# Loads of the mixing stage moved into the merged stage, in buffers laid in the experts' ring; gated heads first

### What does this kernel compute?

```
def _layer(x, S0, past_k, past_v, ...):
    xn = _rms(x, norm1_w)
    zq, zk, zv, hq, hf, hi, hg = _split_proj(xn, w_in)
    ...
    o_da = (_rms(o_da, subln_w) * (1.0 - lam_init)).reshape(B, T, DA_WIDTH)
    o_hg, S_new = _hgrn2(hq, hf, hi, hg, lb, S0, hg_norm_w)
    h = x + jnp.einsum("btc,cd->btd", jnp.concatenate([o_da, o_hg], axis=-1), w_out)
    y = h + _hier_moe(_rms(h, norm2_w), w_rg, b_rg, w_re, b_re, w_gate, w_up, w_down)
    return y, ...
```

### What does the change do?

The staging buffers of `w_out`, the attention heads' rows (`mixA`) and the two input tiles (`xb`) stay where they were in the experts' ring, but the ring is now laid before the merged stage, and that stage's key and value buffers (`KT`, `K`, `Ss`, `Sn`, `V`) lie in it. In the last of its eight units SyncE issues the loads of the heads' rows and of the first two input tiles once the last keys are turned, and those of four blocks of `w_out` once the last scores are made. The blocks of `w_out` are taken in a new order, the gated heads' (4 to 7) first, and GpSimd makes both parts of the gated heads before it touches the attention heads; the first matmul waits for that part alone. Some small buffers of the routing move to places in `qbd` and `mixH`.

```diff
+WS_MIX = 4
+W_ORDER = tuple(range(HEADS, KD)) + tuple(range(HEADS))
...
+def mix_places(m):
+
+    wst = m.ring[:, UP:2 * UP].rearrange("p (c n) -> p c n", c=WS_MIX)
+    mixA = m.ring[:, 2 * UP:3 * UP].rearrange("p (h n) -> p h n", h=HEADS)
+    xb = m.ring[:, 3 * UP:3 * UP + 2 * D].rearrange("p (u d) -> p u d", u=2)
+    return wst, mixA, xb
...
+        ends = [0]
+        for n in (16 * PAGES * 32, KR * PG * 512, DB * 128, DB * 128, VR * PG * 512):
+            ends.append(ends[-1] + n)
+        KT, K, Ss, Sn, V = (m.ring[:, ends[i]:ends[i + 1]] for i in range(5))
...
+            def mix_ahead():
+
+                wst, mixA, xb = mix_places(m)
+                sp.wait_ge(kt_ready, DB * NPG)
+                for i, c in enumerate((slice(0, 256), slice(256, SEQ))):
+                    sp.dma_start(mixA[:, :, c], m.mix_rows[:, :, c].rearrange("h p n -> p h n")).then_inc(m.mix_in[i], 16)
+                for u in range(2):
+                    sp.dma_start(xb[:, u, :], a.x_prompt[0, u * 128:u * 128 + 128, :]).then_inc(m.rows_in[u], 16)
+                sp.wait_ge(scored, DB)
+                for i in range(WS_MIX):
+                    sp.dma_start(wst[:, i, :], out_rows(a, W_ORDER[i])).then_inc(m.wo_in[i], 16)
...
+                if n == DB - 1:
+                    mix_ahead()
                 h = n // 2
                 if n % 2:
                     sp.wait_ge(sn_step, h * DB + DB)
...
-            for k in range(KD):
-                if k >= WS:
-                    sp.wait_ge(w_split, k - WS + 1)
-                sp.dma_start(wst[:, k % WS, :], wo_d[:, k, :]).then_inc(wo_in[k % WS], 16)
-                if k == 2:
-                    load_x(0)
-            load_x(1)
+            for k in range(WS, KD):
+                sp.wait_ge(w_split, k - WS + 1)
+                sp.dma_start(wst[:, k % WS, :], out_rows(a, W_ORDER[k])).then_inc(wo_in[k % WS], 16)
...
                 pool.tensor_copy(hg, g).then_inc(mix_rounded, 1)
+                pool.wait_ge(mix_rounded, 2 * t + 1)
+                pool.tensor_tensor(ml[:, u, HEADS:KD, 0:n], g, hg, ALU.subtract).then_inc(mix_split, 1)
                 if t in (0, 2):
                     pool.wait_ge(mix_in[t // 2], 16)
                 pool.tensor_copy(ho, o).then_inc(mix_rounded, 1)
                 pool.wait_ge(mix_rounded, 2 * t + 2)
-                pool.tensor_tensor(ml[:, u, HEADS:KD, 0:n], g, hg, ALU.subtract).then_inc(mix_split, 1)
                 pool.tensor_tensor(ml[:, u, 0:HEADS, 0:n], o, ho, ALU.subtract).then_inc(mix_split, 1)
...
                     if b == 0:
-                        pe.wait_ge(mix_split, 2 * t + 2)
+                        pe.wait_ge(mix_split, 2 * t + (2 if t else 1))
...
-                    for k in range(KD):
+                    for n_k, k in enumerate(W_ORDER):
                         if t == 0 and b == 0:
-                            pe.wait_ge(w_split, k + 1)
+                            pe.wait_ge(w_split, n_k + 1)
+                            if n_k == HEADS:
+                                pe.wait_ge(mix_split, 2)
...
-            for i, c in enumerate((slice(0, 256), slice(256, SEQ))):
-                act.dma_start(mixA[:, :, c], m.mix_rows[:, :, c].rearrange("h p n -> p h n")).then_inc(mix_in[i], 16)
             load_ln_exp(nc, act)
             for k in range(KD):
                 act.wait_ge(wo_in[k % WS], (k // WS + 1) * 16)
-                act.activation(woh[:, k, :], wst[:, k % WS, :], ACT.Copy).then_inc(w_rounded, 1)
+                act.activation(woh[:, W_ORDER[k], :], wst[:, k % WS, :], ACT.Copy).then_inc(w_rounded, 1)
```

More of the change, by code:

```diff
@@ L125, in build @@
         m.z_stored, m.v_stored, m.mix_stored = (ctx.enter_context(nc.semaphore(n)) for n in ("z_stored", "v_stored", "mix_stored"))
+        m.wo_in = [ctx.enter_context(nc.semaphore(f"m_wo_in{c}")) for c in range(4)]
+        m.rows_in = [ctx.enter_context(nc.semaphore(f"m_x_in{c}")) for c in range(2)]
+        m.mix_in = [ctx.enter_context(nc.semaphore(f"m_mix_in{c}")) for c in range(2)]
         with ExitStack() as middle:
@@ L136, in build @@
                 attention_phase(nc, a, out, m)
-            heads_and_decode_phase(nc, a, out, m)
-        with ExitStack() as late:
+            late = middle
             sb = lambda n, s, dt=F32: late.enter_context(nc.sbuf_tensor(n, s, dt))
             m.ring = sb("ring", [128, RING * (UP + DOWN)])
+            heads_and_decode_phase(nc, a, out, m)
             m.slot_from = sb("slot_from", [128, SLOTS], I32)
@@ L151, in build, with out_rows @@
             moe_phase(nc, a, out, m)
+def mix_places(m):
[3 more added lines that the diff above has]
+    return wst, mixA, xb
+def out_rows(a, k):
+    return a.w_out[0, k * 128:k * 128 + 128, :]
 def scope(nc, ctx):
@@ L908, in heads_and_decode_phase @@
         sb, sem = scope(nc, ctx)
-        V = sb("d_V", [128, VR, PG, 512])
+        ends = [0]
+        for n in (16 * PAGES * 32, KR * PG * 512, DB * 128, DB * 128, VR * PG * 512):
+            ends.append(ends[-1] + n)
+        KT, K, Ss, Sn, V = (m.ring[:, ends[i]:ends[i + 1]] for i in range(5))
+        KT = KT.rearrange("p (c n k) -> p c n k", c=16, n=PAGES)
+        K = K.rearrange("p (r j e) -> p r j e", r=KR, j=PG)
+        Ss, Sn = (x.rearrange("p (b v) -> p b v", b=DB) for x in (Ss, Sn))
+        V = V.rearrange("p (r j e) -> p r j e", r=VR, j=PG)
         z = {n: sb(f"h_z{n}", [128, WS]) for n in "fqg"}
@@ L924, in heads_and_decode_phase @@
         S = sb("h_S", [128, NT + 1, 128])
-        Ss = sb("h_Ss", [128, DB, 128])
-        Sn = sb("h_Sn", [128, DB, 128])
         vblk = sb("h_vblk", [NS, DB, 128])
@@ L945, in heads_and_decode_phase @@
         pt = sb("d_pt", [1, DB * PAGES], I32)
-        K = sb("d_K", [128, KR, PG, 512])
         Vn = sb("d_Vn", [DS, 2, 512])
         sN = sb("d_sN", [128, DS])
-        KT = sb("d_KT", [128, 16, PAGES, 32])
         q4 = sb("d_q4", [128, 2, 4, HEADS, 32])
@@ L1761, in mix_phase, with qbd_part @@
         sb, sem = scope(nc, ctx)
-        WS = 4
-        wst = m.ring[:, UP:2 * UP].rearrange("p (c n) -> p c n", c=WS)
+        WS = WS_MIX
+        wst, mixA, xb = mix_places(m)
+        part = [0]
+        def qbd_part(*shape):
+            n = shape[0] * shape[1] * (shape[2] if len(shape) == 3 else 1)
+            part[0] += n
+            flat = m.qbd[:, :, :, :].rearrange("p b h t -> p (b h t)")[:, part[0] - n:part[0]]
+            if len(shape) == 2:
+                return flat.rearrange("p (x y) -> p x y", x=shape[0])
+            return flat.rearrange("p (x y z) -> p x y z", x=shape[0], y=shape[1])
         woh, wol = sb("m_woh", [128, KD, D], F32R), sb("m_wol", [128, KD, D], F32R)
@@ L1768, in mix_phase @@
         br = sb("m_br", [128, NR])
-        xb = m.ring[:, 3 * UP:3 * UP + 2 * D].rearrange("p (u d) -> p u d", u=2)
         hs = m.ring[:, 3 * UP + 2 * D:3 * UP + 4 * D].rearrange("p (u d) -> p u d", u=2)
@@ L1775, in mix_phase @@
         t4, ohg, oh1, oh2, es, ge = (sb(f"m_{n}", [128, TILES, EG]) for n in ("t4", "ohg", "oh1", "oh2", "es", "ge"))
-        t16 = sb("m_t16", [128, TILES, NG, EG])
-        sel1, sel2, sel, pos = (sb(f"m_{n}", [128, TILES, NE]) for n in ("sel1", "sel2", "sel", "pos"))
+        t16 = qbd_part(TILES, NG, EG)
+        sel1, sel2, sel, pos = (qbd_part(TILES, NE) for _ in range(4))
         pre = sb("m_pre", [128, TILES + 1, NE])
@@ L1801, in mix_phase @@
         last, twice = sb("m_last", [1, NE]), sb("m_twice", [1, NE])
-        over = sb("m_over", [1, SLOTS, NE])
-        ef = sb("m_ef", [1, SLOTS])
-        wo_in = [sem(f"m_wo_in{c}") for c in range(WS)]
+        over = m.mixH[0:1, 0, 0:SLOTS * NE].rearrange("p (s e) -> p s e", e=NE)
+        ef = m.mixH[0:1, 0, SLOTS * NE:SLOTS * NE + SLOTS]
+        wo_in, x_in, mix_in = m.wo_in, m.rows_in, m.mix_in
         wr_in = sem("m_wr_in")
-        x_in = [sem("m_x_in0"), sem("m_x_in1")]
         gate = sem("m_gate")
-        mixA = m.ring[:, 2 * UP:3 * UP].rearrange("p (h n) -> p h n", h=HEADS)
-        mix_in = [sem("m_mix_in0"), sem("m_mix_in1")]
         w_rounded, w_split, mix_rounded, mix_split = (sem(f"m_{n}") for n in (
@@ L1819, in mix_phase @@
         block = ctx.enter_context(nc.Block())
-        wo_d = a.w_out[0, :, :].rearrange("(k p) n -> p k n", p=128)
         xp = a.x_prompt[0, :, :].rearrange("(t p) d -> t p d", p=128)
@@ L1924, in project @@
                     if b == 0:
-                        pe.wait_ge(mix_split, 2 * t + 2)
+                        pe.wait_ge(mix_split, 2 * t + (2 if t else 1))
                     if t >= 2:
                         pe.wait_ge(h_ready, 2 * (t - 2) + b + 1)
-                    for k in range(KD):
+                    for n_k, k in enumerate(W_ORDER):
                         if t == 0 and b == 0:
-                            pe.wait_ge(w_split, k + 1)
+                            pe.wait_ge(w_split, n_k + 1)
+                            if n_k == HEADS:
+                                pe.wait_ge(mix_split, 2)
```

(4 more changed lines are left out.)

### What does the profiler show before the change?

How to read it: one execution, slowest core, us unless ns; L and a number is a source line. 1 busy time by engine, 2 the same in 40 slices (tenths; PEclk the granted TensorE clock), 3 DMA queues, 4 the chain that set the end, 5 groups by cost and what they waited for, 6 DMA issues and landing times. The chain is left out here.

```text
span 1367.2 us, 24179 instructions
## 1 busy us (share of the span) xinstructions
PE 1130.9 (83%) x9100; PEld 842.7 (62%) x9100; DVE 567.5 (42%) x1021; ACT 459.7 (34%) x885; POOL 301.8 (22%) x323
## 2 busy tenths in 40 slices
PE   6989997798989997268677885999937989998885
PEld 6989997587877886145455553777624444443342
DVE  5312011454544553878888873121161221223221
ACT  8011100554544443566767644121100111111111
POOL 4200000000000000332323214222001332335543
PEclk9999999799999999589898896999958999999998
DMA  6321111212021211899999956822405688887221
GB/s 197 95 62 45 49 33 33 79 49 94 32 95 47 80 48 49 279 347 348 298 359 316 327 174 226 278 100 101 161 14 199 159 245 263 262 266 237 50 42 21
DMA packets 165871, 210.47 MB, mean 154 GB/s; under 512 B 24048, under 2 KB 112625, under 8 KB 165762
## 3 DMA queue, kind: packets, MB, share of 16 engines
q1 hardware_dynamic: 144514, 168.70, 37.7%
q0 software_dynamic: 18176, 34.21, 9.5%
q10 hardware_dynamic: 3072, 6.03, 1.2%
HBM read 179.68 MB, written 60.82 MB: 176 GB/s over the span
## 5 line engine op out<-in xcount | busy, mean ns | idle before, releaser
L2254 PE MATMUL ps<-ring,e_xgT 128*128 x400 | 182.3, 610 | 20.6 <-issue 12.3
L2254 PEld LDWEIGHTS ps<-ring,e_xgT 128*128 128x128 f32 x400 | 76.3, 195 | 111.6 <-issue 111.6
L636 PE MATMUL ps<-xh,a_wh 128*128 128x384 f32 (+1 forms) x288 | 100.6, 349 | 6.3 <-ACT a_ro L795 3.3
L636 PE MATMUL ps<-xl,a_wh 128*128 128x384 f32 (+1 forms) x288 | 96.6, 336 | 0.0
L636 PE MATMUL ps<-xh,a_wl 128*128 128x384 f32 (+1 forms) x288 | 96.3, 334 | 0.0
L2286 PE MATMUL ps<-ring,e_hT 128*128 x200 | 90.2, 594 | 3.4 <-DVE e_oE L2367 1.7
L2324 ACT ACTIVATE e_sg<-ps 128x256 f32<-128x256 f32 x32 | 12.2, 382 | 238.7 <-PE ps L2254 238.7
L2211 POOL DMA_INDIRECT out_y_prompt<-e_oE,slot_to x32 | 50.5, 1578 | 162.2 <-issue 125.1
L2360 DVE TENSOR_TENSOR e_hid<-e_sg,ps 128x256 f32<-128x256 f32 x32 | 13.4, 418 | 167.9 <-ACT e_sg L2324 167.9
L1182 POOL TENSOR_TENSOR h_X<-h_X,h_q 128x256 f32<-128x256 f32 (+1 forms) x56 | 44.8, 813 | 167.7 <-ACT h_X L1450 117.7
L350 PE MATMUL ps<-p_wvh,xh 128*128 128x256 f32 (+1 forms) x288 | 81.3, 282 | 0.4 <-POOL xl L304 0.4
(11 more groups left out here) (365 smaller groups left out, 2471.8 us busy)
## 6 DMA issues: line engine op xcount, KB each, us to landing
d_K<-in_cache_k SPq DMA_DIRECT2D x128, 256.0 KB, 4.2
d_V<-in_cache_v SPq DMA_DIRECT2D x128, 256.0 KB, 5.4
ring<-in_w_gate SPq DMA_DIRECT2D x16, 1024.0 KB, 7.1
ring<-in_w_up SPq DMA_DIRECT2D x16, 1024.0 KB, 10.4
ring<-in_w_down SPq DMA_DIRECT2D x16, 1024.0 KB, 13.0
zT<-a_zs POOLq DMA_DIRECT2D x12, 544.0 KB, 3.0
a_w<-in_w_in SPq DMA_DIRECT2D x12, 512.0 KB, 3.8
n_xb<-in_x_prompt SPq DMA_DIRECT2D x8, 512.0 KB, 6.1
```

What stands on the lines that cost most here:

```text
L636: ins = pe.matmul(m.ps[:, 7, 0:w0], left[:, n, k, :], right[:, k, c0:c0 + w0], start=(k == 0 and j == 0), stop=(k == KD - 1 and j == 2))
L2254: ins = pe.matmul(m.ps[:, 2 + u, :], xgT[:, u, k, :], up_k[:, bass.ds(r * KD + k, 1), :].squeeze(1), start=(k == 0), stop=(k == KD - 1))
```

### What were the times without the change?

| | us |
|---|---|
| time, median of 3 (lowest, highest) | 1380.56 (1377.41, 1383.98) |
| the profiled execution, its own time | 1369.24 |
| its span in the trace | 1367.2 |
| PE busy | 1130.9 (83%) |
| DVE busy | 567.5 (42%) |
| ACT busy | 459.7 (34%) |
| POOL busy | 301.8 (22%) |

### Faster or slower?

The kernel needs nearly the same time, 0.38% less.

| us | before | after |
|---|---|---|
| median (lowest to highest), 19 runs each | 1380.92 (1374.38 to 1386.57) | 1373.52 (1363.94 to 1379.74) |
| ratio after to before | | 0.9962, 95% interval 0.9945 to 0.998 |
| profiled execution, its own time | 1369.24 | 1375.07 |
| PE busy | 1130.9 | 1144.0 |

The change makes the kernel faster by 7.4 us in the medians; the ratio, times 1380.9, gives 5.2 us, and its interval 2.8 to 7.6 us. The ratios, here and in the experiments, are those of fast runs alone, which leaves out two slow runs of one kernel, the one with the new order alone (1387.61 and 1388.30 us). The two profiled executions stand the other way round: the one of before was quicker than any of the 19 timed ones, the one of after lies among its own. So the spans must not be subtracted; the stages have to be read one by one.

What follows compares the result with a forecast made beforehand. TensorE's wait for mixing's first operands was taken as the bound, the last block's split timing everything behind. That split comes 9.6 us earlier, counted as 9: 1380.6 - 9 = 1371.6; expected 1371.5 us, between 1366 and 1378.

Steps and rivals of the forecast that it cites:

- The time: Whole kernel: 1380.6 us less a gain of 9 us; 1371.5 us expected, between 1366 and 1378.
- The likeliest outcome: Whole kernel: faster by over 0.5%, chance 0.71; within 0.5% had 0.22, slower 0.07.
- Room for the loads in the merged stage: Merged stage: SyncE issues nothing from 800.48 to 818.14 us, so 5 MB should land without delaying the stage's end.
- The feared other side: Merged stage: early transfers delay last stores or value pages, stage ends some 15 us later, giving 1387; slower: 0.07.
- First matmul and first split: Start of mixing: first block split by 836.0 us, TensorE starts then instead of at 841.45.
- What the last split sets: Mixing: eighth split at about 845.7 us, 9.6 us before 855.3, sets when everything behind runs; whole kernel gains it.
- The pace of the splits: First blocks of weights in mixing: VectorE takes 1.22 us per split, ending the eighth at about 845.7 us.
- The clock: Start of mixing: a later clock rise, or slower reloads, may lose some of the 9.6 us; 9 us counted.

### Why was the prediction right in its direction and too large in its size?

The main cause of the measured outcome is the early loads: with the rows, the input tiles and four blocks of weights in place when mixing begins, the last block of `w_out` is split 17.2 us after mixing's start instead of 23.0 us, the first tile is done 4.1 us sooner, counted from mixing's start, and mixing to its last projection matmul takes 148.3 us instead of 152.3 us. With the ring and the new order but the loads issued when mixing begins, the kernel took 1379.84 us against 1379.23 us before; with the early loads and the old order it took 1375.04 us. So the loads make the gain, the order adds nothing that can be seen, and the ring by itself costs nothing that can be seen. Six profiles agree: where the loads are issued when mixing begins (before, with the new order alone, with ring and order), the second tile begins 29.2 to 29.4 us after mixing's start; where they come early (after, with the old order, with part of GpSimd's work put off), it begins at 22.4 to 25.2 us.

- **The time.** Forecast were 1371.5 us and a gain of 9 us; measured were 1373.5 us and 7.4 us in the medians, 2.8 to 7.6 us by the interval of the ratio. The forecast gain lies above that interval. The likeliest outcome was put at a gain over 0.5%; the medians give 0.54%, the ratio 0.38%. The stage itself, read from one profile on each side, gives 4.0 us. That the time came within 2.0 us of the forecast is therefore in part luck: the medians moved by more than the stage accounts for.
- **Room for the loads in the merged stage: right.** It was argued that nothing is issued there for 17 us, so 5 MB would land without delay. From the last matmul of the scores to mixing's start it took 25.7 us after and 25.6 us before. The feared other side, a merged stage held up by the early transfers, does not show: in its one profile after, the stage took 6.9 us longer, but that had come up before the first early load was issued, and with neither the ring nor the early loads, only the order changed, one profile showed 296.5 us for the stage, the longest of six.
- **First matmul and first split: right.** Forecast at 3.7 us after mixing's start, measured at 3.8 us.
- **What the last split sets: right, but for the clock.** The forecast took 9.6 us at the last split and let everything behind it follow. Measured were 5.8 us at the last split, 5.1 us at the first tile's first half, 4.1 us at its second, and 4.0 us at the last projection matmul.
- **The pace of the splits: the step that failed.** The forecast took VectorE's 1.22 us for every split, from a stretch in which it mostly waited for data, and so put the last split's end at 13.4 us after mixing's start; it came at 17.2 us. After the change the data are there, GpSimd splits the heads' outputs at the same time, and the splits took 1.73 us each, seven in 12.12 us, with no pause. With GpSimd's work on the attention heads and on the second tile moved behind the fourth and the eighth split, the median was 1.22 us again and the eighth ended at 14.9 us; the second tile began 2.7 us earlier than after, and mixing was 2.7 us shorter. So this one term accounts for 2.3 of the 3.8 us by which the last split was late. The other 1.5 us stay even then. In that run the fifth split still met GpSimd and took 1.99 us, and ended 0.5 us later than forecast; the last three, forecast 1.22 us apart, came 1.6 us apart, as ScalarE waited for the reloaded blocks (1.40, 0.53 and 0.42 us).
- **The clock: named, but put too low.** The forecast took off 0.6 us for the clock and for slower reloads together. TensorE's granted clock stayed at the lower of its two levels, 1.2 GHz, until about 861 us after the change, some 20 us into mixing. Before it, most matmuls took the time of that level (0.63 us) until about 853 us, some 21 us into mixing, and 0.39 us from then on; so the clock came up no earlier in the stage, although the first matmul came 5.3 us sooner. These stretches of after (start and end, length, then busy us and instructions of PE, PEld, DVE, ACT and POOL, PE's granted clock as a share of the full one, DMA share, GB/s), and below them those of before, show it:

```profile
852.00:856.00 4.00, 3.43 (x8) 2.17 (x8) 3.41 (x3) 1.29 (x2) 3.38 (x11) 0.50 0.75 147
856.00:860.00 4.00, 3.12 (x7) 1.93 (x7) 1.30 (x2) 0.82 (x1) 1.81 (x11) 0.50 0.16 33
860.00:864.00 4.00, 4.00 (x15) 3.20 (x14) 0.61 (x1) 0.00 (x0) 0.00 (x0) 0.79 1.07 359
864.00:868.00 4.00, 4.00 (x19) 3.32 (x18) 0.69 (x1) 1.03 (x2) 1.54 (x2) 1.00 1.06 384
```

```profile
844.00:848.00 4.00, 2.02 (x4) 0.83 (x3) 0.61 (x1) 0.90 (x1) 3.71 (x8) 0.70 1.02 406
848.00:852.00 4.00, 2.53 (x6) 1.61 (x7) 3.81 (x4) 3.33 (x4) 3.12 (x13) 0.72 0.79 258
852.00:856.00 4.00, 2.81 (x10) 1.95 (x10) 2.25 (x2) 1.06 (x1) 0.36 (x3) 0.85 0.77 191
856.00:860.00 4.00, 4.00 (x19) 3.31 (x18) 0.69 (x1) 0.00 (x0) 0.00 (x0) 1.00 0.50 153
```

  The upper level that before had for a part of 844 to 852 us fell mostly into a wait of 3.2 us and so did little for its matmuls.

  Before, the second half of the first tile ran wholly at the upper level and left PSUM 5.3 us behind the first (856.46 to 861.80); after, it began at the lower one and took 6.3 us (859.92 to 866.25). That is the 1.0 us between the gain at the first half (5.1 us) and at the second (4.1 us). The last block's matmuls of the first half had lost another 0.7 us in the same way: from the end of the eighth split to the first half's start out of PSUM it took 1.8 us after (858.09 to 859.92) and 1.15 us before (855.31 to 856.46), as the first of these matmuls took 0.80 us instead of 0.50 us and the next two 0.63 us instead of 0.39 to 0.40 us. So the clock cost 1.7 of the 5.8 us. What decides when it rises, no run here shows.

What stays open: whether the whole kernel gains more than the 4 us that the stage shows. From mixing's start to the end of the program the three profiles with early loads took 531.4, 531.8 and 532.1 us, the three with late loads 534.9, 536.1 and 536.9 us, 4.2 us apart in the means: what mixing gains is kept to the end, and no more is seen there. The medians say 7.4 us and the ratio 5.2 us, with an interval that allows 4 us; anything beyond would have to lie ahead of mixing, where single profiles differ by more than the effect.

### What carries over to other kernels?

Loads that the next stage's first work waits for are worth moving into a stretch where the queue stands idle, if their buffers can lie where that stage's last readers are already done; measure the tail of the earlier stage to see that it pays nothing. When the data then come early, look at what the old waits had hidden: two engines that each waited for transfers may now work at the same time and slow each other. An operation's duration read in a stretch full of waits is mostly its duration alone, not its duration beside the neighbour that the change wakes up. And the same operations cost more where the clock has not risen yet, here 0.63 us a matmul instead of 0.39 us: time gained ahead of its rise is in part given back.

### What did the runs show of the hardware that was not expected?

VectorE's subtraction of two SBUF tiles and GpSimd's work on SBUF tiles took turns. GpSimd's rows of after, by group (busy us, mean ns | idle before), and those of the run that kept GpSimd apart:

```profile
L1923 POOL TENSOR_TENSOR m_ml<-ring,m_mh 128x512 fp32r<-128x512 f32 x2 | 4.3, 2141 | 0.2
...
L1921 POOL CAST m_mh<-ring 128x512 fp32r<-128x512 f32 x2 | 2.2, 1104 | 0.0
```

```profile
L1925 POOL TENSOR_TENSOR m_ml<-ring,m_mh 128x512 fp32r<-128x512 f32 x2 | 2.6, 1284 | 0.2
...
L1923 POOL CAST m_mh<-ring 128x512 fp32r<-128x512 f32 x2 | 1.2, 612 | 5.1 <-DVE m_wol L2059 5.1
```

The mean of the rounding in after holds one that ran ahead of VectorE's work and one beside it:

```profile
842.82 0.61 POOL L1921 CAST m_mh<-ring 128x512 fp32r<-128x512 f32 x1
...
849.38 1.60 POOL L1921 CAST m_mh<-ring 128x512 fp32r<-128x512 f32 x1
```

Beside VectorE's splits GpSimd's subtraction took 2141 ns instead of 1284 and its rounding 1.60 us instead of 0.61; VectorE's split took up to 2303 ns instead of 1224. In order of time their ends alternate: a GpSimd subtraction at 845.66, a split at 846.73, a GpSimd rounding at 847.20, a split at 848.28. The Trainium skill, page "SBUF — State Buffer", section "Who interferes with whom", states that a VectorE instruction with two inputs in SBUF contends with a GpSimd instruction that reads SBUF, and that the port pair that they share is locked for one of them at a time. The traces here agree: both sides grow, and the slowest split, 2303 ns, is a little less than one split alone and one GpSimd subtraction alone (1224 + 1284 = 2508 ns). By the summary of that page of the Trainium skill the one that is issued second is blocked until the first is done, and the operation off the critical path is the one to move. The run that moved GpSimd's work shows 2.3 us for it at the eighth split and 2.7 us in the stage, and no difference that can be seen in the whole kernel.

The merged stage, which streams the cache, took 284.7, 289.9, 291.3, 291.5, 295.4 and 296.5 us in six profiles, in no order that follows the ring, the loads or the order of heads. This spread of 11.8 us is larger than the whole effect of the change, so one profiled span on each side cannot judge it, while the start of the second tile, counted from mixing's start, repeated within 0.2 us in three kernels.
